# Earlier weight splits around the feed-forward blocks of a hybrid decoder step, and ten opening products

### What does this kernel compute?

```python
def swiglu(h, w_in, w_out):
    gu = h @ w_in
    g, u = jnp.split(gu, 2, axis=-1)
    return (jax.nn.silu(g) * u) @ w_out

def layer(x, p, lp, mix_fn):
    x = x + 0.5 * rmsnorm(swiglu(rmsnorm(x, lp['f1_pre']), lp['f1_in'], lp['f1_out']), lp['f1_post'])
    h = rmsnorm(x, lp['mix_pre'])
    gq, gk, gv, gg, la, sq, sk, sv = project(h, lp['w_in'], lp['gate_w'], lp['gate_b'])
    o_gla, o_sb, new_state = mix_fn(gq, gk, gv, la, sq, sk, sv)
    m = merge(o_gla, gg, o_sb, lp['gla_norm'], lp['sb_norm'], lp['w_out'], x.dtype)
    x = x + rmsnorm(m, lp['mix_post'])
    x = x + 0.5 * rmsnorm(swiglu(rmsnorm(x, lp['f2_pre']), lp['f2_in'], lp['f2_out']), lp['f2_post'])
    gate = jax.nn.sigmoid(rmsnorm(x, lp['ple_pre']) @ lp['ple_w_gate'])
    e = p.astype(x.dtype) @ lp['ple_w_up']
    x = x + rmsnorm(gate * e, lp['ple_post'])
    return x, new_state
```

### What was edited?

The last down stage of each feed-forward places its splits 4 to 7, in place of 5 to 7, in the idle `a_hi`/`a_lo`, and makes each split from the fourth on, and those of the next stage's first weights, earlier (`edge_splits`). In the first up stage of each feed-forward, the splits of the third to fifth weight tiles stand ahead of block conversions and other work; in the first one, that of the third stands ahead of the norm. At the end of the plain group, the product and its low part stand ahead of one split and one block conversion each. Ten products of `ones` with `ident` into a PSUM bank that is overwritten later open TensorE's program. The diff:

```diff
--- before.py
+++ after.py
@@ -363,8 +363,8 @@
                   W0["gate"] + 2: slot_pair(W0["embed"]), W0["gate"] + 3: slot_pair(W0["gate"])}
         a_flat = [t_[:].rearrange("p k t -> p (k t)") for t_ in (a_hi, a_lo)]
         for name in (f"f1_down{ENDS}", f"f2_down{ENDS}"):
-            for n in range(3):
-                PLACED[W0[name] + 5 + n] = tuple(t_[:, 1280 * n:1280 * (n + 1)] for t_ in a_flat)
+            for n in range(4):
+                PLACED[W0[name] + 4 + n] = tuple(t_[:, G_MAX * P * n:G_MAX * P * (n + 1)] for t_ in a_flat)
         tail_flat = b_tail[:].rearrange("p a b k t -> p (a b k t)")
         PLACED[W0["out"] + 2] = (h_flat[0][:, 4 * T:4 * T + SLOT], h_flat[1][:, 0:SLOT])
         PLACED[W0["out"] + 3] = (tail_flat[:, 0:SLOT], tail_flat[:, SLOT:2 * SLOT])
@@ -393,7 +393,8 @@
 
         def edge_splits(last, after):
 
-            return {4: [(last, 5), (last, 6)], 5: [(last, 7), after[0]], 6: [after[1]], 7: after[2:]}
+            return {2: [(last, 3), (last, 4)], 3: [(last, 5), (last, 6)], 4: [(last, 7), after[0]], 5: [after[1]],
+                    6: after[2:]}
 
         def half_bank(quad, c, half):
             return PS[:, 4 * quad + 2 * c + half, 0:HALF]
@@ -793,12 +794,14 @@
                 product(f"{name}_down0", KD, 1, PLAIN, H, h_tiles(first))
                 for n in range(1, ENDS + 1):
                     up_mixed(f"{name}_up{n}", GROUPS[n], n == 1)
-                    last = dict(loop=5, end=KD - 1) if n == ENDS else {}
+                    last = dict(loop=4, end=KD - 1) if n == ENDS else {}
                     product(f"{name}_down{n}", KD, 1, GROUPS[n], H, h_tiles(first + G_FIRST[n]), **last)
                 edge_last(b, H, GROUPS[ENDS], 1)
 
 
             pe.wait_ge(sig["masks_made"], 1)
+            for n in range(10):
+                mm(PS[:, 7, 0:P], ones[:], ident[:], start=True, stop=True)
             first_up(a_tiles(0))
             product("f1_up0", PLAIN - 1, 2, KD, A, first=2)
             plain_end("f1")
@@ -1411,8 +1414,8 @@
                     block_high(f, n)
                 split(Step(0), down0, ticket(Step(0), down0)[0])
                 up_gate(up0, st)
+                up_high(up0, st)
                 block_high(f, 6)
-                up_high(up0, st)
                 act.wait_ge(sig["t_lo"], 7 * f + 4)
                 down_first(Step(0), *ticket(Step(0), down0))
 
@@ -1471,13 +1474,12 @@
                 if b:
                     act.wait_ge(sig["p_in"], 16)
                     fn(p_hi[:], p_raw, ACT.Copy).then_inc(sig["p_hi_ready"], 1)
-                stage(last, KD, down1(j), first=1, end=4)
-                for c in range(4, KD):
+                stage(last, KD, down1(j), first=1, end=2)
+                for c in range(2, KD - 1):
                     t, quad, use = ticket(Step(c), last)
                     for nxt, c_ in edge_splits(last, after)[c]:
                         split_edge(nxt, c_, t)
-                    if c < KD - 1:
-                        down1(j)(Step(c), t, quad, use)
+                    down1(j)(Step(c), t, quad, use)
 
             nc.scalar.preload_act_table_set("natural_log_exp_and_others")
             act.dma_start(vec[:], a["vec"]).then_inc(sig["vec_in"], 16)
@@ -1496,19 +1498,20 @@
                 fn(flat(y[:, k]), flat(x[:, k]), ACT.Square).then_inc(sig["sq_ready"], 1)
                 if k == 5:
                     split(Step(0), "f1_up0", None)
+            split(Step(1), "f1_up0", ticket(Step(1), "f1_up0")[0])
             norm(0)
             nc.scalar.preload_act_table(ACT.Silu)
             up("f1_up0")(Step(0), *ticket(Step(0), "f1_up0"))
-            st = Step(1)
-            split(st, "f1_up0", ticket(st, "f1_up0")[0])
             block_high(0, 0)
-            up("f1_up0")(st, *ticket(st, "f1_up0"))
             st = Step(2)
             split(st, "f1_up0", ticket(st, "f1_up0")[0])
+            up("f1_up0")(Step(1), *ticket(Step(1), "f1_up0"))
             block_high(0, 1)
+            split(Step(3), "f1_up0", ticket(Step(3), "f1_up0")[0])
             up("f1_up0")(st, *ticket(st, "f1_up0"))
             block_high(0, 2)
-            stage("f1_up0", PLAIN, up("f1_up0"), first=3, end=PLAIN - 1)
+            up("f1_up0")(Step(3), *ticket(Step(3), "f1_up0"))
+            stage("f1_up0", PLAIN, up("f1_up0"), first=4, end=PLAIN - 1)
             plain_end("f1")
             ffn("f1", 0, [("in", 0), ("in", 1), ("in", 2), ("rest", 0)])
             edge(0, "mix_pre")
@@ -1743,10 +1746,12 @@
             split_edge("f2_up0", 3, T0["f2_up0"] + 2)
             block_high(1, 0)
             up("f2_up0")(Step(1), *ticket(Step(1), "f2_up0"))
+            split_edge("f2_up0", 4, T0["f2_up0"] + 2)
             block_high(1, 1)
             up("f2_up0")(Step(2), *ticket(Step(2), "f2_up0"))
             block_high(1, 2)
-            stage("f2_up0", PLAIN, up("f2_up0"), first=3, end=PLAIN - 1)
+            up("f2_up0")(Step(3), *ticket(Step(3), "f2_up0"))
+            stage("f2_up0", PLAIN, up("f2_up0"), first=4, end=PLAIN - 1)
             plain_end("f2")
             ffn("f2", 2, [("embed", 0), ("gate", 0)])
 
@@ -2028,10 +2033,10 @@
                 block_low(f, 3)
                 block_low(f, 4)
                 out_of(up0, j, st, t, quad, use)
+                product_of(up0, st, quad, use)
                 split(Step(0), f"{name}_down0")
-                product_of(up0, st, quad, use)
+                up_low(up0, st)
                 block_low(f, 5)
-                up_low(up0, st)
                 block_low(f, 6)
 
             def down1(st, t, quad, use):
@@ -2076,12 +2081,11 @@
                 if b:
                     dve.wait_ge(sig["p_hi_ready"], 1)
                     v.tensor_tensor(p_lo[:], p_raw, p_hi[:].bitcast(F32), ALU.subtract).then_inc(sig["p_lo_ready"], 1)
-                stage(last, KD, down1, first=1, end=4)
-                for c in range(4, KD):
+                stage(last, KD, down1, first=1, end=2)
+                for c in range(2, KD - 1):
                     for nxt, c_ in edge_splits(last, after)[c]:
                         split_edge(nxt, c_)
-                    if c < KD - 1:
-                        down1(Step(c), *ticket(Step(c), last))
+                    down1(Step(c), *ticket(Step(c), last))
 
 
             dve.wait_ge(sig["vec_in"], 16)
@@ -2103,6 +2107,7 @@
                     dve.wait_ge(sig["sq_used"], k)
                 v.tensor_tensor(sum_sq[:], flat(y[:, 0]) if k == 1 else sum_sq[:], flat(y[:, k]), ALU.add).then_inc(
                     sig["sq_used"], 2 if k == 1 else 1)
+            split(Step(1), "f1_up0")
             dve.wait_ge(sig["rstd_ready"], 1)
             st = Step(0)
             t, quad, use = ticket(st, "f1_up0")
@@ -2112,29 +2117,30 @@
             block_values(0, 0, 1, 3)
             up_low("f1_up0", st)
             block_values(0, 0, 3, 4)
+            block_values(0, 0, 4, 8)
+            block_values(0, 1, 0, 4)
             st = Step(1)
-            split(st, "f1_up0")
-            block_values(0, 0, 4, 8)
-            block_values(0, 1, 0, 2)
             t, quad, use = ticket(st, "f1_up0")
             out_of("f1_up0", 0, st, t, quad, use)
             block_low(0, 0)
             product_of("f1_up0", st, quad, use)
-            block_values(0, 1, 2, 4)
+            block_values(0, 1, 4, 6)
             up_low("f1_up0", st)
+            split(Step(2), "f1_up0")
             block_difference(0, 0)
+            block_values(0, 1, 6, 8)
+            block_low(0, 1)
             st = Step(2)
-            split(st, "f1_up0")
-            block_values(0, 1, 4, 8)
-            block_low(0, 1)
             t, quad, use = ticket(st, "f1_up0")
             out_of("f1_up0", 0, st, t, quad, use)
             block_difference(0, 1)
             product_of("f1_up0", st, quad, use)
             block_sum(0, 0)
             up_low("f1_up0", st)
+            split(Step(3), "f1_up0")
             block_sum(0, 1)
-            stage("f1_up0", PLAIN, up("f1_up0", 0), first=3, end=PLAIN - 1)
+            up("f1_up0", 0)(Step(3), *ticket(Step(3), "f1_up0"))
+            stage("f1_up0", PLAIN, up("f1_up0", 0), first=4, end=PLAIN - 1)
             block_low(0, 2)
             plain_end("f1", 0)
             ffn("f1", 0, [("in", 0), ("in", 1), ("in", 2), ("rest", 0)])
@@ -2531,17 +2537,20 @@
             up_low("f2_up0", st)
             block_low(1, 0)
             block_difference(1, 0)
-            block_values(1, 1, 4, 8)
+            split_edge("f2_up0", 4)
             st = Step(2)
             t, quad, use = ticket(st, "f2_up0")
             out_of("f2_up0", 4, st, t, quad, use)
             block_low(1, 1)
             product_of("f2_up0", st, quad, use)
+            block_values(1, 1, 4, 6)
+            up_low("f2_up0", st)
+            block_values(1, 1, 6, 8)
             block_difference(1, 1)
-            up_low("f2_up0", st)
             block_sum(1, 0)
             block_sum(1, 1)
```

(3 more changed lines are left out.)

### Where does the old version spend its time?

How to read it: one execution, slowest core, us unless ns; L and a number is a source line. 1 busy time by engine, 2 the same in 40 slices (tenths; PEclk the granted TensorE clock), 3 DMA queues, 4 the chain that set the end, 5 groups by cost and what they waited for, 6 DMA issues and landing times.

```text
span 1216.0 us, 23032 instructions
## 1 busy us (share of the span) xinstructions
PE 1163.2 (96%) x9198; PEld 1122.2 (92%) x9198; DVE 784.5 (65%) x1095; ACT 554.2 (46%) x756; POOL 97.5 (8%) x139
## 2 busy tenths in 40 slices
PE   7999999999998899999998999989999999999895
PEld 7999999999998889999877699989999999999894
DVE  5863887368844866655378747853788358854756
ACT  5433555135633532312389745433455225543644
POOL 1500000000011012121040010000000000002002
PEclk9999999999999899999999999989999999999998
DMA  5213331232224022213055251103432232224202
GB/s 214 71 44 117 117 103 53 89 137 104 69 70 140 20 83 75 70 55 109 1 170 197 70 174 36 36 27 97 139 104 69 88 122 103 86 60 140 96 1 74
DMA packets 45421, 110.27 MB, mean 91 GB/s; under 512 B 5474, under 2 KB 11634, under 8 KB 45218
## 3 DMA queue, kind: packets, MB, share of 16 engines
q1 hardware_dynamic: 43538, 103.13, 25.5%
q0 software_dynamic: 1232, 5.01, 1.2%
q10 hardware_dynamic: 576, 1.08, 0.2%
HBM read 103.57 MB, written 5.64 MB: 90 GB/s over the span
## 4 chain that ended last, share of the span: by engine, by line
PE 85%; DVE 7%; ACT 4%; issue 2%; DMA 1%; SPq 0%; POOL 0%; DVEq 0%; ACTq 0%
PE PS L573 38%; PE PS L768 28%; PE PS L586 10%; PE PS L881 1%; DVE w_lo L1804 1%; PE PS L738 1%; ACT w_hi L1245 1%; PE PS L1057 1%; PE PS L607 1%; PE PS L908 1%; DMA raw<-in_w_in 1%; PE PS L938 0%; DVE hold_h L1988 0%; DVE work L2020 0%; PE PS L982 0%
## 5 line engine op out<-in xcount | busy, mean ns | idle before, releaser
L1804 DVE TENSOR_TENSOR w_lo<-raw,w_hi 128x1024 fp32r<-128x1024 f32 (+2 forms) x78 | 111.1, 1424 | 102.6 <-ACT w_hi L1245 102.6
L1245 ACT ACTIVATE w_hi<-raw 128x1024 fp32r<-128x1024 f32 (+2 forms) x79 | 95.2, 1205 | 143.9 <-PE PS L573 122.8
L573 PE MATMUL PS<-a_hi,w_hi 128*128 128x272 f32 x656 | 140.8, 297 | 16.1 <-DVE w_lo L1804 7.8
L768 PE MATMUL PS<-a_lo,w_hi 128*128 128x272 f32 x512 | 148.7, 290 | 0.0
L768 PE MATMUL PS<-a_hi,w_lo 128*128 128x272 f32 x512 | 147.6, 288 | 0.0
L768 PE MATMUL PS<-a_hi,w_hi 128*128 128x272 f32 x512 | 147.4, 288 | 0.0
L573 PE MATMUL PS<-a_lo,w_hi 128*128 128x272 f32 x656 | 138.1, 292 | 0.0
L573 PE MATMUL PS<-a_hi,w_lo 128*128 128x272 f32 x656 | 137.6, 291 | 0.0
L573 PE MATMUL PS<-h_hi,w_hi 128*128 128x272 f32 x608 | 126.2, 289 | 2.1 <-DVE h_lo L1919 2.1
L573 PE MATMUL PS<-h_lo,w_hi 128*128 128x272 f32 x608 | 125.5, 288 | 0.0
L573 PE MATMUL PS<-h_hi,w_lo 128*128 128x272 f32 x608 | 125.3, 287 | 0.0
(11 more groups left out here) (468 smaller groups left out, 2573.1 us busy)
## 6 DMA issues: line engine op xcount, KB each, us to landing
raw<-in_f_in SPq DMA_DIRECT2D x86, 512.0 KB, 4.1
raw<-in_f_out SPq DMA_DIRECT2D x64, 256.0 KB, 2.8
raw<-in_w_rest SPq DMA_DIRECT2D x40, 256.0 KB, 2.8
raw<-in_f_out SPq DMA_DIRECT2D x32, 192.0 KB, 2.4
raw<-in_w_out SPq DMA_DIRECT2D x8, 512.0 KB, 4.3
raw<-in_ple_w_gate SPq DMA_DIRECT2D x8, 512.0 KB, 4.2
x<-in_x SPq DMA_DIRECT2D x8, 272.0 KB, 6.8
out<-x SPq DMA_DIRECT2D x8, 272.0 KB, 2.2
```

The source lines that it names most:

```text
L573: last = mm(PS[0:width, 4 * quad + 2 * c + half, 0:HALF], wt[:, cols], act[:, k, half * HALF:(half + 1) * HALF], start=(k == 0 and n == 0) ...
L768: last = mm(PS[:, 4 * quad + bank, 0:HALF], w_[:, k * P:(k + 1) * P], a_[:, k, :], start=(start and k == 0 and i == 0), stop=(stop and k = ...
L1245: fn(pair[0][:, 0:width], raw[:, slot, 0:width], ACT.Copy).then_inc(sig["split_hi"], 1)
L1804: v.tensor_tensor(pair[1][:, 0:width], raw[:, slot, 0:width], pair[0][:, 0:width].bitcast(F32), ALU.subtract).then_inc(sig["split_lo"], 1)
```

### How fast was the old version?

| | us |
|---|---|
| median of 3 runs | 1216.39 (1215.98 to 1219.51) |
| profiled execution, its own time | 1217.76 |
| profiled execution, span | 1216.0 |
| TensorE matmul busy | 1163.2 (96%) |
| VectorE busy | 784.5 (65%) |
| ScalarE busy | 554.2 (46%) |
| GpSimd busy | 97.5 (8%) |

### What happened to the run time?

Run time went down by 1.6%.

The kernel after takes 1198.84 us (median of 4 runs, 1197.85 to 1200.21) against 1217.95 us before (4 runs, 1215.98 to 1220.13): ratio 0.9843, 95% interval 0.982 to 0.9867. The span of the profiled execution falls from 1216.0 to 1197.4 us, by 18.6 us. TensorE's busy time reads nearly the same (1163.2 and 1163.5 us), but the second figure holds 4.6 us of the opening products. Without them the kernel's own matmuls take about 4.3 us less, and TensorE's other time falls by about 14.3 us: most of what went is waiting, and the rest is matmuls that ran slower before.

What follows compares the result with a forecast made beforehand. TensorE bounds the kernel, busy 1163.2 of 1216.0 us, so only its waits can be won back. The terms sum to about 21 us, less 1 to 2 us returned, giving 1197 us, range 1191 to 1206.

Steps and rivals of the forecast that it cites:

- four places: TensorE's waits at both feed-forwards' starts and ends, for weight splits or work behind them; the prediction's sum was about 21 us.
- what was taken off for a return: Where an edge's chain of norm, update and conversion ends last, 1 to 2 us of the gain were expected back.
- The second start: Second feed-forward's start: 5.3 us wait for the fifth step's low weights plus some 2 us at half clock, 7.3 us won.
- The first start and the plain ends: First feed-forward's start wins 2.5 us of low-weight waits; storing the last plain product earlier wins perhaps 1.5 of 2.1 us.
- The second end: Second feed-forward's end: loses its half of the 4.4 us waited for GpSimd's sum, about 2 us won.
- The first end: First feed-forward's end: 5.5 us of waits for ScalarE's square and GpSimd's sum, plus about 2 us of half clock, won.
- VectorE is free there: First feed-forward's end: splits two tiles earlier leave VectorE free, so the 3.3 us and 2.3 us waits go, counted as 5.5 us.
- The opening products: Kernel's start: ten products in TensorE's idle first microseconds win 0.4 us, as input conversions and the sum of squares pace steps.
- The rival that they carry the gain: Kernel's start: the products' warm TensorE carries the gain; without them 3 us or more are lost, ratio 0.987 or more.
- The named danger: Fifth split delays VectorE, so the sixth step's weights come late, with half clock at both starts and late transfers at ends.
- the 1222 us of that case: Time near which the kernel would end if the fifth split delayed VectorE's following work; chance of slower 0.03.

### Why was the prediction nearly right, and where it was off?

**The main cause.** The prediction held that TensorE waited at four places for work that stood behind weight splits, or for the splits themselves, on ScalarE and VectorE, and that the change lets those waits go. That is what happened, but for part of the wait at the end of the first feed-forward. The span shrank by 18.6 us: 8.6 us at the start of the second feed-forward, 5.5 us at the end of the first, 3.9 us at the start of the first and 2.0 us at the end of the second, with 1.4 us given back elsewhere. Each of the two larger parts, put alone into the kernel before, won its share: splitting the fifth weight tile of the second feed-forward ahead of block conversions took the time from 1218.72 to 1210.32 us, the earlier splits at the two ends took it to 1210.02 us. The predicted 1197 us stands against 1198.84 us measured. Some of that closeness is luck: the end of the first feed-forward won 2.0 us less than forecast and the opening products 0.5 us less, the two starts together won some 1.2 us more, and what was taken off for a return has another cause than the one given.

**The second start.** Forecast: 5.3 us of wait for the fifth step's low weights and some 2 us of half clock behind it, 7.3 us. The early split of the fifth weight tile alone won 7.74 us there; the whole change won 8.60 us, with the plain end's share (below). That the two prices are separate was shown by filling the wait with products that nobody reads: the weights came just as late, but the two steps behind took 24.39 us in place of 26.54 us, at a granted clock of 1.00 throughout, where the kernel before has 0.50 until about 805 us. In the kernel before the clock fell within the wait of 5.3 us, in which TensorE stood idle (0.97 from 796 to 798 us, 0.50 from 798 to 800 us): to the lower of its two levels, 1.2 in place of 2.4 GHz. The Trainium skill, on its page "TensorE: Matmul & The Clock Gate" (section "The HAM clock gate"), lists these two states of the clock and says that an idle TensorE falls to the lower one. The windows with 1.00 and 0.50 agree; values between, such as 0.65, come where a window holds some of both.

**The first start and the plain ends.** Forecast: 2.5 us for low weights at the first start, and 1.5 of 2.1 us for the last plain product's low part in the two feed-forwards. All of both went: TensorE no longer waits for either. The first start won 3.9 us, 0.4 us more than the waits of 3.5 us that it lost. Neither part was run alone. The trace with only the early fifth split keeps the 2.1 us for the plain products and takes 0.86 us more at the second start than the whole change, which fits.

**The second end.** Forecast: about 2 us of wait for GpSimd's sum. It went, and 1.96 us were won.

**The first end, the term that was mis-sized.** Forecast: 5.5 us of waits and 2 us of half clock. Measured: 5.5 us in all, of which 4.2 us are less idle time of TensorE and 1.35 us are faster matmuls. The wait for ScalarE's square (3.3 us) went, but GpSimd's sum was still waited for (2.1 us of 2.3). The step "VectorE is free there" failed. The forecast read one line, the subtraction at 394.46 us, for both waits, but it holds up the square alone: the addition that GpSimd's sum needs had started at 389.69 us, ahead of it. The change then put this split, that of the mixer's first remaining weight tile, ahead of that addition: it ends at 384.8 us, and the addition follows at once. The split is so late because its load may start only when the split two weights earlier is done. With the split moved behind the addition, GpSimd's wait went, but the stretch became only 0.26 us shorter: 1.5 us of two other waits and 0.9 us more of a third took its place. With the two ends' edits alone on the kernel before, 6.4 us were won here, in an execution in which the mixer's loads were shorter (a median of 4.5 us in place of 5.0 us). So what bounds this place in the kernel after is the chain of loads and splits through two landing slots, and the prediction saw only the order of work.

**The opening products.** Forecast: 0.4 us won. None was: the first sum of squares comes at 28.05 us, before it came at 27.98 us. They do what they can do, 18 matmul records in 2 us where there were 11, but TensorE then waits 1.6 us for the converted input and after that for VectorE's sum. The rival that they carry the gain falls: without them the kernel took 1195.87 us, ratio 0.9805 against 0.9843 with them, with overlapping intervals. With one split moved in both, measured side by side, 1194.67 us without them stood against 1197.53 us with them. Whether they cost anything stays open: the two traces of that pair are level when the first block products start (120.79 and 120.74 us) and part only later, where the loads at the first end come later in one of them.

**What was given back.** Forecast: 1 to 2 us, where an edge's chain of norm, update and conversion ends last. In the traces it was 1.4 us: 0.9 us in the mixer and 0.4 us in the rest. The number came by luck. In the mixer no wait grew; the granted clock is at 0.50 from 652 to about 659 us, where the kernel before had such a stretch at 662 to 665 us. And it is this one execution: in the traces of the six other kernels, three of them with the earlier splits at all four places, the mixer takes 354.7 to 354.8 us, as before. The rest takes 80.0 to 81.1 us in them, and either end of that with and without the earlier splits.

**The other side.** The named danger, that the sixth step's weights come late because work is put off, did not come about: from 774 to 804 us TensorE has no idle time at a granted clock of 1.00. The forecast gave no sum for the 1222 us of that case. Late loads at the first end, its other half, are there, but they took away part of a gain and no more.

### What carries over to other kernels?

Where a matmul engine that is 96% busy waits, look at what stands ahead of the awaited instruction on its own in-order engine: moving one weight split forward past conversions that are needed later won 7.7 us, the wait and the half clock behind it, and no later wait grew for it. At the end of the first feed-forward moving splits forward helped only until their loads became the limit: the load waits for a landing slot, and a split that is moved ahead of an addition makes that addition wait for the load. More landing slots were not tried. Work that is to warm the matmul engine won nothing here, since the conversions of the input and VectorE's sum paced the steps that follow.

### What did the runs show of the hardware?

The price of a wait in clock differs between executions. The first end of the kernel before took 65.47 us, and 62.63 us in another kernel whose program is the same up to there. Of the 2.84 us, 1.0 us is less idle time of TensorE and 1.8 us are faster matmuls: the granted clock stayed at 0.50 until about 405 us in one and until about 400 us in the other. A wait of 2.0 us at the start of the first feed-forward left the clock at 1.00 in two executions and brought it to 0.50 in two others, all with the same program up to there; the stretch then took 96.5 and 96.6 us, and 97.4 us. So the clock alone makes one place differ by 0.9 and by 1.8 us between executions, which is also the size of the smaller terms here.

At the start the profile gives a granted clock of 1.00 while matmuls run at 11 records in 2 us, and also where they run at 18; there the records are to be read, not that column.
